# A two-layer hybrid backbone on one core: the context rows' work behind the entry into layer 1

**Profiler page.** How to read it: one execution, slowest core, us unless ns; L and a number is a source line. 1 busy time by engine, 2 the same in 40 slices (tenths; PEclk the granted TensorE clock), 3 DMA queues, 4 the chain that set the end, 5 groups by cost and what they waited for, 6 DMA issues and landing times.

```text
span 1716.5 us, 27096 instructions
## 1 busy us (share of the span) xinstructions
PE 1651.5 (96%) x10508; PEld 1461.9 (85%) x10508; DVE 1095.7 (64%) x1959; ACT 674.0 (39%) x1292; POOL 157.2 (9%) x171
## 2 busy tenths in 40 slices
PE   6999999999989999999999998999999899999997
PEld 4999788778979899899899878998879788888885
DVE  5889687684575665676666688725783744444446
ACT  4433467764463122122122155325673632222221
POOL 1000365330000000000000000003450000000000
PEclk9999999999999999999999999999999999999999
DMA  8534430013012432323323303203032132222221
GB/s 335 180 122 148 108 84 19 20 50 148 25 41 107 147 138 107 147 114 130 144 101 132 137 25 100 73 1 99 1 101 98 50 104 96 96 97 98 98 98 49
DMA packets 30259, 170.39 MB, mean 99 GB/s; under 512 B 3920, under 2 KB 6864, under 8 KB 12112
## 3 DMA queue, kind: packets, MB, share of 16 engines
q1 hardware_dynamic: 30160, 169.03, 27.8%
HBM read 156.17 MB, written 2.10 MB: 92 GB/s over the span
## 4 chain that ended last, share of the span: by engine, by line
PE 84%; DVE 8%; ACT 3%; issue 3%; DMA 2%; SPq 1%; POOL 0%; DVEq 0%; ACTq 0%
PE ps L1134 24%; PE ps L898 15%; PE ps L900 14%; PE ps L899 14%; PE ps L950 3%; PE ps L1040 2%; PE ps L1065 2%; PE ps L964 2%; PE ps L984 1%; PE ps L1018 1%; DVE nmax L2530 1%; PE ps L1028 1%; PE ps L979 1%; DVE h L2201 1%; PE ps L817 1%
## 5 line engine op out<-in xcount | busy, mean ns | idle before, releaser
L1502 ACT ACTIVATE whi<-raw 128x2048 fp32r<-128x2048 f32 x83 | 158.5, 1910 | 309.9 <-PE ps L900 281.9
L2047 DVE TENSOR_TENSOR wlo<-raw,whi 128x2048 fp32r<-128x2048 f32 x83 | 190.1, 2290 | 114.2 <-ACT whi L1502 113.8
L898 PE MATMUL ps<-whi,uhi 128*128 128x512 f32 x640 | 249.9, 390 | 0.5 <-DVE wlo L2047 0.5
L900 PE MATMUL ps<-whi,ulo 128*128 128x512 f32 x640 | 249.1, 389 | 0.0
L899 PE MATMUL ps<-wlo,uhi 128*128 128x512 f32 x640 | 249.1, 389 | 0.0
L1134 PE MATMUL ps<-ahi,whi 128*128 128x384 f32 (+1 forms) x720 | 215.3, 353 | 1.1 <-ACT relu L1890 1.1
L1134 PE MATMUL ps<-alo,whi 128*128 128x384 f32 (+1 forms) x720 | 215.2, 352 | 0.0
L1134 PE MATMUL ps<-ahi,wlo 128*128 128x384 f32 (+1 forms) x720 | 215.2, 352 | 0.0
L2465 DVE SCALAR_TENSOR_TENSOR ada_junk<-raw,silu_rows 128x1024 bf16<-128x1024 f32 x160 | 195.5, 1222 | 25.7 <-DMA raw<-in_w_ada_t 23.0
L898 PE MATMUL ps<-whi,ahi 128*128 128x256 f32 x592 | 170.1, 287 | 5.3 <-DVE alo L2162 2.4
L900 PE MATMUL ps<-whi,alo 128*128 128x256 f32 x592 | 167.5, 283 | 0.0
(11 more groups left out here) (252 smaller groups left out, 3066.3 us busy)
## 6 DMA issues: line engine op xcount, KB each, us to landing
raw<-in_w_ff SPq DMA_DIRECT2D x64, 1024.0 KB, 4.8
raw<-in_w_ada_t SPq DMA_DIRECT2D x40, 1024.0 KB, 4.8
raw<-in_w_in_odd SPq DMA_DIRECT2D x9, 1024.0 KB, 4.9
first_raw<-in_w_ada SPq DMA_DIRECT2D x8, 1024.0 KB, 21.5
raw<-in_w_in_even SPq DMA_DIRECT2D x8, 1024.0 KB, 4.9
h<-in_x SPq DMA_DIRECT2D x4, 1024.0 KB, 7.7
raw<-in_w_out_even SPq DMA_DIRECT2D x4, 1024.0 KB, 5.9
raw<-in_na_bias SPq DMA_DIRECT2D x4, 1024.0 KB, 5.0
```

The costliest lines, as they stand in the source:

```text
L898: pe.matmul(dst, lhs[0], rhs[0], start=first, stop=False)
L900: return pe.matmul(dst, lhs[1], rhs[0], start=False, stop=last)
L1502: act.activation(whi[w % 2][:, :, :], raw[r % 2][:, :, :], ACT.Copy).then_inc(s_hi, 1)
L2047: dve.tensor_tensor(wlo[w % 2][:, :, :], raw[r % 2][:, :, :], whi[w % 2][:, :, :].bitcast(F32), ALU.subtract).then_inc(s_lo, 1)
```

**Old kernel.**

- median of 3 runs: 1719.86 us
- the profiled execution: 1718.24 us, span 1716.5 us
- TensorE busy: 1651.5 us (96%)
- VectorE busy: 1095.7 us (64%)
- ScalarE busy: 674.0 us (39%)
- TensorE's granted clock over the span: 0.996
- TensorE's share of the chain that ended last: 84%

**Computes.**

```python
for layer in range(2):
    a_lat = modulate(rms_norm(h, g[0]), mod[0], mod[1])
    a_ctx = modulate(rms_norm(hc, g[0]), mod_c[0], mod_c[1])
    o_lat, o_ctx = mixer(a_lat, a_ctx, ...)          # layer 0 even, layer 1 odd
    h = h + mod[2] * rms_norm(o_lat, g[1])
    f = relu(modulate(rms_norm(h, g[2]), mod[3], mod[4]) @ w_ff1) ** 2 @ w_ff2
    h = h + mod[5] * rms_norm(f, g[3])
    # layer 0 does the same for the context rows hc
# the odd mixer: a @ w_in gives gq, gk, gv (grouped-query) and nq, nk, nv (neighbourhood);
# gq and gk are normed by head and rotated before the scores
```

**Patch.** At the boundary into layer 1 VectorE does the gate product, root and residual adds of the context rows after the eight latent slices and after the split of the second unit; ScalarE squares them after the copies of the first unit's results. The context slices are all copied to `tmp` by ScalarE, four ahead of the copies of the third unit's results and four behind them; the first four wait for the sums of the first queries' squares (a new semaphore) and no longer for the whole of `process_odd`. In VectorE's order the low halves of the context slices stand where they stood, in the third unit's turn. TensorE turns the first queries behind the fourth unit, not the third. In the opening of layer 0 the quarters of the second unit's split come one step earlier on ScalarE and one to four steps earlier on VectorE.

```diff
         def copied_by_scalar(n):
...
-                return name[1] % 4 != 3
+                return name[1] % 4 != 3 or name[0] == "pre10" and name[2] == 1
...
-        turned_two_later = {2: 0, 4: 2, 6: 4}
+        turned_two_later = {3: 0, 4: 2, 6: 4}
...
-                norm_entry(pre, W_IN1, {1: [quarter(1)], 3: [quarter(2)], 4: [last_tile], 5: [quarter(3)],
-                                        8: [square(4), square(5)]})
+                norm_entry(pre, W_IN1, {1: [quarter(1)], 3: [quarter(2)], 4: [last_tile], 5: [quarter(3)]})
...
+            def context_slices(slices):
+
+                a = norm_span("pre10", 1)
+                for k in slices:
+                    n = tg_index["pre10", k, 1]
+                    act.wait_ge(s_tlo, TS["pre10"] + KT + max(k - 3, 0))
+                    copy_group(("pre10", k, 1))
+                    wait_group_copied(act, n)
+                    act.activation(ahi[:, k, a], tmp[:, n % 4, 0:a.stop - a.start], ACT.Copy).then_inc(s_thi, 1)
...
                     if (layer, u) == (1, 2):
-                        act.wait_ge(s_post, POST["in1"] + 1)
-                        split_groups("pre10", 1)
+                        act.wait_ge(s_sums, 1)
+                        context_slices(range(4))
...
+                    if (layer, u) == (1, 0):
+                        pre_square("post01", 4)
+                        pre_square("post01", 5)
+                    if (layer, u) == (1, 2):
+                        context_slices(range(4, KT))
                     if layer == 1 and u + 2 < n_units:
                         split_hi(w0 + u + 2)
...
-                    if j >= 6:
-                        split_hi_part(W_IN0 + 1, 2 * j - 12)
-                        split_hi_part(W_IN0 + 1, 2 * j - 11)
+                    if j in (5, 6):
+                        split_hi_part(W_IN0 + 1, 2 * j - 10)
+                        split_hi_part(W_IN0 + 1, 2 * j - 9)
...
-                added = lambda t: lambda: (settled(), residual(post, t))
-                norm_entry(pre, W_IN1, {2: [quarter(1)], 4: [quarter(2)], 5: [lambda: whole(5)],
-                                        6: [quarter(3), lambda: post_root(post, 4, 2)], 7: [added(4)], 8: [added(5)]})
+                norm_entry(pre, W_IN1, {2: [quarter(1)], 4: [quarter(2)], 5: [quarter(3)]})
+                whole(5)
+                post_root(post, 4, 2)
+                settled()
+                residual(post, 4)
+                residual(post, 5)
                 pre_root(pre, 4)
...
-                    link(dve.tensor_reduce(sums, sq, AX.X, ALU.add))
+                    if u == 0:
+                        dve.tensor_reduce(sums, sq, AX.X, ALU.add).then_inc(s_sums, 1)
+                        dve.wait_ge(s_sums, 1)
+                    else:
+                        link(dve.tensor_reduce(sums, sq, AX.X, ALU.add))
...
                 for j in range(1, KT):
+                    if j == KT - 1:
+                        split_lo_part(W_IN0 + 1, 0)
+                        split_lo_part(W_IN0 + 1, 1)
                     first_lo(j - 1, 0)
...
+                split_lo_part(W_IN0 + 1, 2)
                 first_lo(KT - 1, 0)
+                split_lo_part(W_IN0 + 1, 3)
                 for k in range(KT + 1):
                     if k < KT:
                         first_copy(k, 1)
-                    if k < 4:
-                        split_lo_part(W_IN0 + 1, k)
                     if k:
                         first_lo(k - 1, 1)
```

More of the change, by code:

```diff
@@ L322, in build @@
         s_post = sem("stage_processed")
+        s_sums = sem("first_query_squares_summed")
         s_vc = sem("vector_chain")
@@ L1623, in ff_boundary @@
                 quarter = lambda j: lambda: split_hi_quarter(W_IN1, j)
-                square = lambda t: lambda: pre_square(post, t)
-                norm_entry(pre, W_IN1, {1: [quarter(1)], 3: [quarter(2)], 4: [last_tile], 5: [quarter(3)],
-                                        8: [square(4), square(5)]})
+                norm_entry(pre, W_IN1, {1: [quarter(1)], 3: [quarter(2)], 4: [last_tile], 5: [quarter(3)]})
             def copy_group(name):
```

**After the run.** New time over old: 0.9959, so close to no change.

The changed kernel took 1713.1 us (median of 4 runs, 1712.66 to 1714.47) against 1721.07 us for the kernel before in the same series: ratio 0.9959, 95% interval 0.9948 to 0.9971, about 7 us faster. A second series gave 1714.18 us against 1719.88 us, ratio 0.9969 (0.9960 to 0.9979), about 5.3 us. The profiled execution has a span of 1710.9 us, 5.6 us less than before.

A forecast was written before the change was run, and what follows sets the result against it. TensorE, busy 96% of the span, was taken to set the time, so only its waits could be won: 3.9 us at the boundary plus 0.6 in the opening, 4.5 us, from 1719.9 to 1715.3 us, range 1712.8 to 1718.3.

The forecast's parts named there:

- the outcome held likeliest, within 0.3%: Whole kernel: time within 0.3% of the kernel before, chance 0.60; faster by over 0.3% had 0.35, slower 0.05.
- the second unit's split at 1032.9: Boundary into layer 1: ScalarE's split for the second unit starts near 1032.9, where before it started at 1038.33.
- the second unit at 1037.1: Boundary into layer 1: the second unit starts near 1037.1 instead of near 1042.5, 5.4 us earlier.
- the end of the third unit's split at 1048.0: Layer 1: VectorE does context work and waits for the squares, so this split ends near 1048.0, just in time.
- the fourth unit at 1063.0: Layer 1: first queries end near 1060.7, the fourth unit's split near 1063.0; that unit starts 4.8 us earlier.
- The wait of the fourth unit for its low half: Layer 1: TensorE would be ready at 1061.5, while VectorE's split for the fourth unit ends near 1063.0.
- The sum: Boundary gain: the fourth unit starts 4.8 us earlier, and the moved transposes of 0.87 leave 3.9 us.
- slack until the fifth unit: Layer 1: copies and slices of the context rows have slack until the fifth unit; no size given.
- The feared way to slower: Layer 1: first queries and context slices, in series on VectorE, delay fourth and fifth units some 7 us more, giving 1722.
- The opening: Opening: TensorE waits 2.2 us for VectorE's pieces; the second unit's split partly leaves that chain, gaining 0.6 us.
- Nothing else changes on TensorE: TensorE beyond boundary and opening: nothing else changes, so the gain of 3.9 + 0.6 = 4.5 us lasts.

**Why the prediction was right, and where it was too small.**

The forecast was 1715.3 us, a gain of 4.5, in a range of 1712.8 to 1718.3. Measured were 1713.1 us, a ratio of 0.9959 to the kernel before (0.9948 to 0.9971), 7 us, and in a second, larger series 0.9969 (0.9960 to 0.9979), 5.3 us. The direction and the mechanism held. The interval of the larger series, 3.6 to 6.9 us, holds the forecast 4.5; that of the first, 5.0 to 8.9 us, does not, and the outcome held likeliest, within 0.3%, did not come.

**The main cause.** At the boundary into layer 1 VectorE did the context rows' gate product, root and residual adds, and ScalarE their squares, among the latent slices and ahead of the second unit's split. They now come behind both. TensorE had waited 3.01 us ahead of the second unit, and 1.53 us among the last five slices of the first unit for a low half; after the change it does not wait ahead of the second unit, and 0.39 us among those slices. The stretch from the gate rows (eight products ahead of the boundary) to the turn behind the seventh unit shrank from 136.63 to 132.77 us. With the boundary changed alone, the kernel took 1714.97 us against 1719.88, ratio 0.9973 (0.9963 to 0.9982), with 132.75 us in that stretch.

**The boundary, step by step.** The forecast placed the second unit's split at 1032.9, the second unit at 1037.1, the end of the third unit's split at 1048.0 and the fourth unit at 1063.0. Moved by the 1.61 us by which this trace is early at the gate rows, the measured points are 1032.9, 1037.5, 1047.7 and 1062.8. The second unit came 5.0 us earlier and not 5.4: its low half was done 0.4 us before, and what it followed directly were the first unit's own products. The wait of the fourth unit for its low half, which gives part of the gain back, was put at 1.5 us and was 0.97. Another 0.3 us was lost that the forecast did not have: the first product behind that wait took 0.50 us and not 0.23. The sum was 3.9 us forecast and 3.86 measured. The mechanism was right at each of these places, as VectorE's and ScalarE's order was followed to the next point where TensorE needs them; that the sum fits to 0.04 us is luck, since errors of 0.3 to 0.5 us cancel.

**What keeps the gain.** The forecast said that the context rows' copies and slices have slack until the fifth unit. With the order of this change they have: up to the turn behind the seventh unit TensorE waits for none of them. With the context slices made as before, behind the whole of the first queries' processing, TensorE stopped 4.2 us among the third unit's tiles, its clock was then at half from 1062 to 1068, and the kernel took 1720.73 us, ratio 1.0009 (0.9999 to 1.0018): no gain was left. With the first queries turned behind the third unit, TensorE waited 2.00 us for the copy of a context slice that held the PSUM bank, and the kernel took 1717.17 us, ratio 0.9981 (0.9972 to 0.9990), so about 3 us of the gain stayed. The feared way to slower, later units waiting some 7 us beyond the forecast for VectorE, did not occur.

**The opening** was forecast to give 0.6 us of its 2.2 us of waits. These waits fell by 0.6 us. From the last block of sixteen products with `first_raw` to the turn behind the second unit of layer 0, three traces with the old opening took 35.41 to 35.43 us and five with the new one 34.56 to 34.84, so the opening gives 0.6 to 0.9 us. By time the opening changed alone took 1718.73 us against 1719.88, ratio 0.9994 (0.9985 to 1.0003), which does not settle it.

**Not counted was the clock.** "Nothing else changes on TensorE" took a wait at its own length. With only the opening changed, and so the old boundary, one trace has 3.0 us of waiting ahead of the second unit and then a granted clock of 0.50, about 1.2 GHz, for some 3 us; the stretch took 138.24 us instead of 136.63. The kernel before showed 1.00 behind the same wait in its trace, so the forecast's rows could not show the 1.61 us. In the three traces that hold the changed boundary whole (the change twice, and the boundary alone) the clock stayed at 1.00 and the stretch is 132.75 to 132.77 us.

**How much of the gain that is stays open.** The boundary's 3.9 and the opening's 0.6 to 0.9 give 4.5 to 4.8 us, which the larger series' interval holds without the clock. Over its runs the mean granted clock was 0.9957 with the change (10 runs) and 0.9955 without (30 runs), so in that series the clock hardly differed. Twelve throwaway products put into the old wait raised the mean granted clock from 0.9947 (21 runs) to 0.9958 (11 runs), but changed the time by a ratio of 0.9995 (0.9986 to 1.0004), which includes no gain. The first series' 7 us came from four runs on each side: the kernel before had a median of 1721.07 us there and 1719.88 in 30 runs, and the change's four runs had a mean clock of 0.9970. In the first pair of traces the span fell by 5.6 us: 3.86 at the boundary, 0.85 by the opening, and 0.81 in the first 42 us, before the moved splits could act. The same block of products starts anywhere from 41.18 to 42.13 us in the traces, and it was both early and late with the new opening, so those 0.81 us belong to the execution.

**What to carry to other kernels.**

Work that only later stages need can leave the chain of the next one, but follow it to where it lands: here 5.0 us won at the second unit became 3.9 by the turn behind the seventh, without splitting the moved copies in two no gain was left, and without turning the results one unit later about 3 us were. Check who holds the PSUM bank before filling an apparent gap with a transpose. A wait of about 3 us on TensorE costs its own length and, in some executions, half-clock products behind it, so compare the granted clock behind the wait in more than one trace. When a small change moves a late mark, count from a point just ahead of the change: the opening's mark moved by 1.66 us, of which 0.85 was the change.

**What was not expected of the hardware.**

- The same 3.0 us wait was followed by a granted clock of 1.00 in one execution and of 0.50 for about 3 us in another, a difference of 1.61 us over the stretch.
- A wait of 3.08 us with shorter ones of 0.35 and 0.76 us soon after it was followed by 0.50 from 1062 to 1068; the stretch was 6.4 us longer than in the changed kernel, where the waits alone give 3.2. A wait of only 2.00 us was followed by 0.52 to 0.63 over 4 us.
- In the first 24 us a clock of 1.00 in the stretches can mislead. The kernel before's trace shows 0.57 from 20 to 24 us, the changed kernel's 1.00 throughout. But the changed kernel's rows ran at the slow rate earlier: two products of 512 columns took 1.93 us at 16.85, where the stretch from 16 to 20 us shows 1.00, and 1.10 us at 19.83. The duration of a row says more than the clock column there:

```profile
16.85 1.93 PE L1197 MATMUL ps<-silu_diag,kons 128*128 128x512 f32 x2
...
19.83 1.10 PE L1197 MATMUL ps<-silu_diag,kons 128*128 128x512 f32 x2
```
